# A fifth pair of high and low weight buffers in a two-layer encoder trunk on eight cores

### What is the reference?

```python
D_MODEL, SEQ, DEPTH, CHUNK = 1024, 1024, 2, 64      # float32 throughout
def gmlp_mixer(hn, ...):                            # layer 0
    u, v = jnp.split(jax.nn.gelu(hn @ w_in + b_in), 2, axis=-1)        # w_in 1024 x 4096
    v = layer_norm(v, ln_g, ln_b)
    ...
    mixed = jnp.einsum('gij,bnjgd->bnigd', ws, v) + b_s.T[None, None, :, :, None]
    return (u * mixed.reshape(bsz, seq, GMLP_HALF)) @ w_out            # 2048 x 1024
def swa_sink_mixer(hn, k_band, v_band, w_q, sinks, w_o, cos, sin):     # layer 1
    ...                                             # w_q, w_o 1024 x 1024, window of 2 chunks
def swiglu(hn, w_gate_up, w_down):
    gate, up = jnp.split(hn @ w_gate_up, 2, axis=-1)                   # 1024 x 5632
    return (jax.nn.silu(gate) * up) @ w_down                           # 2816 x 1024
def reference(...):
    h = x
    for layer in range(DEPTH):
        if layer == N_A_LAYERS:                     # 1
            k_band, v_band = shared_kv(h, kv_norm, w_kv, cos, sin)
        hn = rms_norm(h, norm_mix_pre[layer])
        ...                                         # mix = one of the two mixers
        h = h + rms_norm(mix, norm_mix_post[layer])
        ff = swiglu(rms_norm(h, norm_ffn_pre[layer]), f_w_gate_up[layer], f_w_down[layer])
        h = h + rms_norm(ff, norm_ffn_post[layer])
    return h
```

### Which lines change?

`NW` counts the pairs WH and WL and goes from 4 to 5, 16 KB more in each partition; `dynamic_dma_scratch_size`, memory that is set aside for transfers issued by GpSimd, is set to 1024, and the kernel issues no such transfers. `hi(i)` now waits for unit i - 5. Calls written with `+ NW` move by themselves; the hunks move the others, so that each place in ScalarE's and VectorE's order splits the unit after the one it split before.

```diff
--- before.py
+++ after.py
@@ -62,7 +62,9 @@
 U_D1 = U_G1 + 2 * N_G
 UNITS = U_D1 + N_DOWN
 NR = 4
-NW = 4
+NW = 5
+
+DMA_SCRATCH = 1024
 
 U_MORE = U_O + 1
 NR_MORE = 2
@@ -1130,7 +1132,7 @@
             norm(2)
             for q in range(2):
                 xt_hi(2, "q", q)
-            hi(U_Q + 2)
+            hi(U_Q + 3)
 
             act.wait_ge(unit_done, U_KV + 1)
             nc.scalar.activation(shift_kv[CHUNK:P, :], ps[0:CHUNK, 2 + S_KV % 2, 0:2 * P], ACT.Copy).then_inc(kv_shifted, 1)
@@ -1175,22 +1177,22 @@
             copy_probs(0)
             out_hi(0)
             queries(1)
-            hi(U_O + 1)
             hi(U_O + 2)
+            hi(U_O + 3)
             exps(1, 0)
             exps(1, 1)
             copy_probs(1)
-            hi(U_O + 3)
+            hi(U_G1)
             out_hi(1)
-            hi(U_G1)
             hi(U_G1 + 1)
+            hi(U_G1 + 2)
             square_own(3, 0)
             square_own(3, 1)
-            hi(U_G1 + 2)
+            hi(U_G1 + 3)
             for q in range(2):
                 xt_hi(3, "o", q)
             square_h(3, "o")
-            hi(U_G1 + 3)
+            hi(U_G1 + 4)
             ffn(1)
             square_own(4, 0)
             square_own(4, 1)
@@ -1355,7 +1357,8 @@
             split_bias(0)
             for i in range(1, NW):
                 lo(i)
-                split_bias(i)
+                if i < N_V:
+                    split_bias(i)
             for c in range(N_V):
                 lo(2 * c + NW)
                 add_halo_rows(c)
@@ -1405,14 +1408,14 @@
                 gain_own(n, 1)
                 residual(n, "o")
                 if n == 2:
-                    half_lo(U_Q, 0)
+                    half_lo(U_Q + 1, 0)
                 xt_lo(n, "o", 0)
                 if n == 2:
-                    half_lo(U_Q, 1)
+                    half_lo(U_Q + 1, 1)
 
             norm(1)
             xt_lo(1, "o", 1)
-            for i in range(1, NW):
+            for i in range(2, NW):
                 lo(U_G0 + i)
 
             def ffn(layer):
@@ -1453,7 +1456,7 @@
             xt_lo(2, "o", 1)
             xt_lo(2, "q", 0)
             xt_lo(2, "q", 1)
-            lo(U_Q + 1)
+            lo(U_Q + 2)
 
             def rope(src, a, b, dst, table, heads, prod, prod_count, rot):
 
@@ -1521,30 +1524,30 @@
 
             place_values()
             queries(0)
-            lo(U_Q + 2)
+            lo(U_Q + 3)
             dve.wait_ge(sink_turned, 1)
             maxima(0)
-            lo(U_Q + 3)
+            lo(U_O)
             normalise(0)
             queries(1)
-            lo(U_O)
+            lo(U_O + 1)
             out_lo(0)
             maxima(1)
-            lo(U_O + 1)
+            lo(U_O + 2)
             normalise(1)
-            lo(U_O + 2)
+            lo(U_O + 3)
             out_lo(1)
-            lo(U_O + 3)
             lo(U_G1)
+            lo(U_G1 + 1)
             gain_own(3, 0)
             gain_own(3, 1)
             residual(3, "o")
-            half_lo(U_G1 + 1, 0)
+            half_lo(U_G1 + 2, 0)
             xt_lo(3, "o", 0)
-            half_lo(U_G1 + 1, 1)
+            half_lo(U_G1 + 2, 1)
             xt_lo(3, "o", 1)
             dve.wait_ge(h_root, TILE[3, "o"] + 1)
-            for i in range(2, NW):
+            for i in range(3, NW):
                 lo(U_G1 + i)
             ffn(1)
             gain_own(4, 0)
@@ -1642,7 +1645,7 @@
                             mask=mask))
         own_rows.append(own)
 
-    nc = bacc.Bacc("TRN2", target_bir_lowering=False, num_devices=CORES)
+    nc = bacc.Bacc("TRN2", target_bir_lowering=False, num_devices=CORES, dynamic_dma_scratch_size=DMA_SCRATCH)
     args = [nc.dram_tensor(name, in_maps[0][name].shape, F32, kind="ExternalInput").ap() for name in _INS]
     y = nc.dram_tensor("y", [P, D], F32, kind="ExternalOutput").ap()
     build_trunk(nc, *args, y)
```

### Where does the old version spend its time?

One profiled execution on the slowest core, in us unless ns is written; L12 is line 12 of the kernel. 1 busy time (PEld: TensorE's weight loads), 2 busy tenths in 40 slices (PEclk: granted clock), 3 DMA queues, 4 the chain that ended last, 5 costly groups with the idle time before them and its releaser, 6 DMA issues.

```text
span 463.2 us, 5426 instructions; the slowest of 8 cores (459.4 to 463.2 us)
## 1 busy us (share of the span) xinstructions
PE 443.3 (96%) x2095; PEld 353.2 (76%) x2095; DVE 342.7 (74%) x358; ACT 283.1 (61%) x336; POOL 32.4 (7%) x54
## 2 busy tenths in 40 slices
PE   7999899999999999999999999989889999999994
PEld 5888686776887787888888888877657788877783
DVE  4882889986446878766767554478897998878875
ACT  5873954543327868556564634368577987676662
POOL 4003020000002420000000000131001100000000
PEclk9999999999999999999999999989999999999999
DMA  7999568874452399866557566422798699999981
GB/s 206 340 294 353 195 191 297 254 249 161 175 183 91 101 292 320 291 222 234 220 185 249 212 252 203 172 91 91 223 320 292 231 320 330 326 329 347 343 298 47
DMA packets 17084, 110.35 MB, mean 238 GB/s; under 512 B 2579, under 2 KB 2579, under 8 KB 4510
## 3 DMA queue, kind: packets, MB, share of 16 engines
q1 hardware_dynamic: 17042, 109.97, 70.8%
q10 hardware_dynamic: 16, 0.03, 0.0%
HBM read 109.47 MB, written 0.52 MB: 237 GB/s over the span
## 4 chain that ended last, share of the span: by engine, by line
PE 60%; DMA 14%; DVE 14%; ACT 8%; issue 2%; POOL 1%; SPq 0%; DVEq 0%; POOLq 0%; ACTq 0%
PE ps L547 33%; PE ps L554 19%; DMA raw<-weights 9%; DVE WL L1205 9%; ACT WH L941 4%; DMA b_low<-b_below 3%; DMA h_own<-x_own 1%; PE ps L692 1%; PE ps L678 1%; PE ps L693 1%; PE ps L691 1%; PE ps L680 1%; PE ps L656 1%; ACT XS L993 1%; DVE XS L1238 1%
## 5 line engine op out<-in xcount | busy, mean ns | idle before, releaser
L1205 DVE TENSOR_TENSOR WL<-raw,WH 128x2048 fp32r<-128x2048 f32 x96 | 219.0, 2287 | 70.8 <-ACT WH L941 70.2
L941 ACT ACTIVATE WH<-raw 128x2048 fp32r<-128x2048 f32 x98 | 187.1, 1915 | 76.8 <-PE ps L547 49.7
L547 PE MATMUL ps<-WH,XS 128*128 128x512 f32 (+1 forms) x496 | 123.7, 390 | 1.0 <-DVE XS L1238 0.8
L547 PEld LDWEIGHTS ps<-WH,XS 128*128 128x128 f32 x496 | 91.5, 188 | 20.9 <-DVE XS L1238 1.9
L547 PE MATMUL ps<-WL,XS 128*128 128x512 f32 (+1 forms) x248 | 65.7, 386 | 0.0
L547 PE MATMUL ps<-WH,HS 128*128 128x512 f32 x240 | 59.6, 390 | 0.0
L547 PEld LDWEIGHTS ps<-WL,XS 128*128 128x128 f32 x248 | 46.2, 188 | 9.5
L547 PEld LDWEIGHTS ps<-WH,HS 128*128 128x128 f32 x240 | 44.9, 188 | 9.3
L554 PE MATMUL ps<-WH,XS 128*128 128x512 f32 (+1 forms) x160 | 44.7, 403 | 2.8 <-DVE v_halo L1305 1.5
L554 PE MATMUL ps<-WL,XS 128*128 128x512 f32 (+1 forms) x160 | 43.1, 393 | 0.2
L554 PEld LDWEIGHTS ps<-WH,XS 128*128 128x128 f32 x160 | 29.2, 195 | 10.3 <-DVE XS L1234 2.0
(11 more groups left out here) (178 smaller groups left out, 412.0 us busy)
## 6 DMA issues: line engine op xcount, KB each, us to landing
raw<-weights SPq DMA_DIRECT2D x98, 1024.0 KB, 7.4
ln<-ln_gb SPq DMA_DIRECT2D x4, 512.0 KB, 13.3
g_post<-gains SPq DMA_DIRECT2D x4, 512.0 KB, 9.4
raw<-weights SPq DMA_DIRECT2D x2, 512.0 KB, 7.9
h_own<-x_own SPq DMA_DIRECT2D x1, 512.0 KB, 5.2
y<-xn_own SPq DMA_DIRECT2D x2, 256.0 KB, 2.1
h_halo<-x_halo SPq DMA_DIRECT2D x1, 256.0 KB, 5.8
ws_st<-ws_own SPq DMA_DIRECT2D x1, 256.0 KB, 19.2
```

The lines of the kernel that those rows point to most:

```text
L547: mm = nc.tensor.matmul(dst, own_part(x, k, part), w[u % NW][:, slot * width:(slot + 1) * width], start=k == first, stop=k == last)
L941: nc.scalar.activation(WH[i % NW][:, :], raw[r][:, :], ACT.Copy).then_inc(w_hi, 1)
L1205: nc.vector.tensor_tensor(WL[i % NW][:, :], raw[RAW[i][0]][:, :], f(WH[i % NW][:, :]), ALU.subtract).then_inc(w_lo, 1)
```

### What were the times without the change?

| | |
|---|---|
| time, median of 3 runs | 473.11 us (464.32, 475.61, 473.11) |
| span of the profiled execution, core 2 | 463.2 us (its cores 459.4 to 463.2) |
| own time of the profiled execution | not recorded beside its span |
| TensorE busy | 443.3 us (96%), 2095 matmuls |
| VectorE busy | 342.7 us (74%), of it 219.0 in 96 low splits of 2.287 us |
| ScalarE busy | 283.1 us (61%), of it 187.1 in 98 high copies of 1.915 us |
| weights' DMA queue | 109.97 MB, 70.8% of 16 engines over the span |
| chain of work that ended last | TensorE 60%, DMA 14%, VectorE 14%, ScalarE 8% |

### What happened to the run time?

The edit cost 1.4% of the run time.

The change made the kernel slower: 470.57 us, median of 4 runs (469.63 to 471.27), against 468.72 (464.13 to 475.61, 4 runs) before. The ratio is 1.0136, 95% interval 1.0111 to 1.0162, taken against the 464.13 and 464.32 us of before. Some executions of these programs, of either kernel, take 2% or more longer with a lower granted clock on some cores, which sits in some of the medians, and the ratios leave them out.

The account below looks back on a forecast made before the run. TensorE was taken to bound most of the kernel, so only idle time could be won: 2.1 + 1.0 - 1.0, about 2 us off 473.1, giving 471.0 us, between 461.0 and 475.5.

Parts of the forecast that it names:

- the cost of splits standing ahead of activations: ScalarE and VectorE wait for a later load before freeing a PSUM bank; about 1 us subtracted from the gain.
- the idle window read for it: 300 to 320 us, DMA share 0.17: loads stand still because splits wait for a pair that TensorE hasn't finished.
- The gain, "about 2 us", from weights one unit ahead: Last layer's saturated queue starts up to one unit, 3.1 us, ahead; TensorE wins back idle time, 2.1 + 1.0 - 1.0.
- the 2.1 us that TensorE idles between 400 and 440 us: Saturated load queue, DMA share 0.99; most of this idle time, taken as want of weights, was to be won back.
- the 2.1 us that it waits for the gated product: TensorE's existing wait for VectorE's gated product, cited beside the 1 us cost of later-freed PSUM banks.
- The 1.6 us idle between 345 and 360 us: TensorE idle time between 345 and 360 us, of which some was to be won back by weights arriving earlier.
- The rival that the prediction named: Saturated stage: every bank freed one load (3.1 us) later, some 3 us slower, about 476 us; no separate chance given.

### Why was the prediction wrong?

**The main cause.** The kernel got slower because the change moved the high copy of one unit, the second of layer 1's output projection, ahead of ScalarE's copies of the keys and queries, and the program doesn't issue the load of just that unit before VectorE has read the key and value rows for the last time. ScalarE waits 8.0 us for it, the keys are copied at 333.0 us instead of 328.2, TensorE waits 4.0 to 5.8 us ahead of the scores on every core, and the attention (from the statistics of norm 2 to those of norm 3) takes 61.06 us instead of 55.79, mean of the eight cores. Loading that unit into a ring buffer that comes free earlier, all the rest of the change kept, gave a ratio to the kernel before of 0.9992 (0.9969 to 1.0015) instead of 1.0136. The kernel before with four pairs, given the same late load at the same place, lost as much: 1.0142. And with the load left late but its copy moved behind the keys and the first probabilities the ratio was 0.9996.

**The step that failed: the cost of splits standing ahead of activations, "about 1 us".** The prediction held that ScalarE and VectorE, with each split one place sooner in their order, wait for a later load before they do the work behind it. That mechanism was right; its size and its place were wrong. It was put at about 1 us and thought of as one load interval, 3.1 us at worst, in the saturated last layer. It costs 5.3 us in the attention, where the load is issued into an idle queue, but late: the program makes it wait for VectorE's last reading of the key and value rows. The unit's own buffer doesn't lie over these rows and had been free since 302.7 us, while the load was issued at 324.65; one condition guards two buffers, and no run splits it. This cost alone turned the sign of the forecast. The prediction took the rate of loads as what limits a split and never asked of each moved split which buffer its unit goes to and what releases its load. The plan of raw buffers in the code and the attention's order on ScalarE held the answer, and the idle window read for it ended at 320 us, just ahead of the place.

**The gain, "about 2 us", from weights one unit ahead.** The first half came, the second didn't. The weights did come one unit ahead: with the load in the ring, and so without the stall, the last low split starts at 449.7 us instead of 453.4. But the last feed-forward block (from the statistics of norm 3 to those of norm 4) didn't get shorter, 101.2 us against 100.6 before. The split that stands ahead of the gated product is also one unit further on, so the last product, and TensorE's last transposes behind it, still come as late (431.6 against 431.9 us). The prediction counted the 2.1 us that TensorE idles between 400 and 440 us as idle for want of weights, and beside it the 2.1 us that it waits for the gated product as a sign of the cost. They are the same 2.1 us: the gated product is the only thing that TensorE's matmuls wait for in that window of the kernel before. They are also those of one core, the slowest; the eight cores idle 0.2 to 2.1 us there. With the product put ahead of the split, on top of five pairs and the load in the ring, that wait was gone and the block took 99.2 us, 1.4 less than before. The same order with four pairs was not run, so the share of the fifth pair in this isn't shown. The 1.6 us idle between 345 and 360 us stayed as well (13.46 us busy of 15 with the load in the ring, 13.40 before). Of it TensorE waits 1.1 us for VectorE's normalised probabilities in both kernels, and for no weights.

**What was not foreseen on the good side.** Layer 0's feed-forward block became 0.93 us shorter, with all five kernels of five pairs at 157.9 us and both of four pairs at 158.8. In the kernel before TensorE's weight loads wait 1.5 us for low splits there, and in the changed one that wait is gone.

**The number.** 471.0 us was forecast and 470.57 measured, but that nearness is luck: the 473.11 us from which the forecast subtracted was the median of three times between 464.32 and 475.61, and the ratio, taken against 464.13 and 464.32 us, shows the change to go the other way, by 1.36%. That lies within the 2% to which 92% was given, on the side that wasn't expected. The rival that the prediction named, about 3 us slower by banks freed late in the saturated stage, had the direction right, but its cause is not the one: from norm 3 to norm 4 the changed kernel takes 100.5 us, and the kernel before 100.6. What exists of it is small: with the load in the ring TensorE waits 1.35 us for the gated product there, mean of the eight cores, against 0.85 before.

### What carries over to other kernels?

When a pipeline is made deeper and each engine has a fixed order, list for every instruction that moves ahead what it waits for at its new place, and with it the buffer of its load and the condition that releases that load; the mean rate of the queue says nothing of a load that may not be issued yet. Where one condition guards several buffers, check whether each needs it. A prefetch step may stand in front of work on the critical path only if its data has surely landed, otherwise the step goes behind that work, which cost nothing measurable here (ratio 0.9996). And here a lead of one more buffer gained nothing in the last block as long as the work that frees accumulators stood behind the later split.

### What did the runs show of the hardware that was not expected?

TensorE's clock made the stall dearer. The 32 matmuls of the first scores, which take 1.10 us in the kernel before, take 1.98 after the 5.5 us wait (kernel before, then after):

```profile
329.37 1.10 PE L863 MATMUL ps<-kT,qT 64*64 64x128 f32 x32 [0.34 <-ACT qT L1149]
```

```profile
334.07 1.98 PE L865 MATMUL ps<-kT,qT 64*64 64x128 f32 x32 [5.51 <-ACT qT L1151]
```

The granted clock from 333 to 335 us, where they start, is 0.50, the lower of the two levels, 1.2 instead of 2.4 GHz:

```profile
333.00:335.00 2.00, 0.93 (x19) 0.96 (x23) 0.00 (x0) 1.98 (x5) 0.00 (x0) 0.50 1.04 283
```

All eight cores of the changed kernel show the 1.98 or 1.99 us, after waits of 3.7 to 5.5 us. The kernel of four pairs with the same stall shows the same 0.50 there, the one with the load in the ring 1.00. Over the eight cores the wait ahead of the scores grew by 4.4 us on average (5.0 against 0.6) and these matmuls by 0.9, together the 5.3 us by which the attention grew.

A load of 1 MB issued into an idle queue, with two more issued right behind it, took 6.5 us to land, in the saturated queue 13.8 (median). The late issue and the full queue are two costs, and in this case the late issue hurt.

Taking the memory set aside for GpSimd's transfers had no price that shows, in a kernel that issues no such transfers: the kernel with five pairs and the early load runs at 0.9992 of the time before (0.9969 to 1.0015). The Trainium skill, page "SBUF — State Buffer", section "SBUF size: 192, 224, or 256?", gives this reserve as 16 KiB in each partition; no run here measures its size, and one pair of weight buffers takes just 16 KB.
